# Stick-breaking value blocks that hold high and low part side by side, and another order of the memory heads

### What does this kernel compute?

```python
def one_block(args):                       # stick-breaking, one block of 128 queries
    q_blk, blk = args
    q_pos = blk * SB_BLOCK + jnp.arange(SB_BLOCK)
    mask = key_pos[None, :] < q_pos[:, None]
    z = jnp.einsum('bhqd,bhkd->bhqk', q_blk, kf)
    log_beta = jax.nn.log_sigmoid(z)
    log_rem = jnp.where(mask, jax.nn.log_sigmoid(-z), 0.0)
    later = lax.cumsum(log_rem, axis=3, reverse=True) - log_rem
    w = jnp.where(mask, jnp.exp(log_beta + later), 0.0)
    return jnp.einsum('bhqk,bhkd->bhqd', w, vf)

def memory_cross_attention(x, mem, w_q, w_kv, w_o):
    q = (x @ w_q).reshape(B, S, MEM_HEADS, MEM_HEAD_DIM)
    kv = (mem @ w_kv).reshape(B, MEM_LEN, 2, MEM_HEADS, MEM_HEAD_DIM)
    k, v = kv[:, :, 0], kv[:, :, 1]
    s = jnp.einsum('bshd,bmhd->bhsm', q, k) * (MEM_HEAD_DIM ** -0.5)
    p = jax.nn.softmax(s, axis=-1)
    o = jnp.einsum('bhsm,bmhd->bshd', p, v).reshape(B, S, D_MODEL)
    return o @ w_o
```

### What does the change do?

The value tile of a pair holds, for every key block and head, 64 columns of the high part and 64 of the low part side by side, so a matmul takes 128 weight columns and writes 128 rows: the product with the high part in the first 64 rows, with the low part in the other 64. `sb_values` makes one pass over the key blocks with the high part of the turned weights and a second with their low part (the product low by low, which was left out, is now included). Two more ScalarE copies per pair of steps and head bring the lower rows to `sb_low`, and VectorE adds them (`fold`). In the memory heads chunk 2 of the next head goes ahead of the first turn of the probabilities, chunk 3 between the two turns, and the accumulators are taken in another order.

```diff
--- before.py
+++ after.py
@@ -107,13 +107,12 @@
             far_hi, far_lo = sb(st, "far_hi", [P, 16, HALF], F32R), sb(st, "far_lo", [P, 16, HALF], F32R)
         x_hi = sb(ctx, "x_hi", [P, KT, SEQ], F32R)
         x_lo = sb(ctx, "x_lo", [P, KT, SEQ], F32R)
-        sq_hi, sq_lo, sk_hi, sk_lo, sv_hi, sv_lo, beta = [], [], [], [], [], [], []
+        sq_hi, sq_lo, sk_hi, sk_lo, sv, beta = [], [], [], [], [], []
 
         def stick_set(stack, j):
             for to, name in ((sq_hi, "sq_hi"), (sq_lo, "sq_lo"), (sk_hi, "sk_hi"), (sk_lo, "sk_lo")):
                 to.append(sb(stack, f"{name}{j}", [P, SEQ], F32R))
-            for to, name in ((sv_hi, "sv_hi"), (sv_lo, "sv_lo")):
-                to.append(sb(stack, f"{name}{j}", [P, QT, P], F32R))
+            sv.append(sb(stack, f"sv{j}", [P, QT, 2, 2, SB_DIM], F32R))
             beta.append(sb(stack, f"beta{j}", [P, 2, SEQ]))
 
         with ExitStack() as st:
@@ -170,7 +169,8 @@
                 stick = sb(s2, "stick", [P, 2, SEQ + 1])
                 wT_hi, wT_lo = sb(s2, "wT_hi", [P, 2, SEQ], F32R), sb(s2, "wT_lo", [P, 2, SEQ], F32R)
                 vT = sb(s2, "vT", [P, SEQ])
-            for pieces in (sq_hi, sq_lo, sk_hi, sk_lo, sv_hi, sv_lo, beta):
+                sb_low = sb(s2, "sb_low", [P, 2, 2 * P])
+            for pieces in (sq_hi, sq_lo, sk_hi, sk_lo, sv, beta):
                 pieces.reverse()
             gate_sb = sb(st, "gate_sb", [P, EARLY, SEQ])
             with ExitStack() as s2:
@@ -261,6 +261,7 @@
         acc_saved, acc_back = sem("acc_saved"), sem("acc_back")
         w_ready, wt_ready, wt_hi, wt_split, sbo_ready, sbo_stored = (
             sem(n) for n in ("w_ready", "wt_ready", "wt_hi", "wt_split", "sbo_ready", "sbo_stored"))
+        sb_folded = sem("sb_folded")
         sbo_hi_done, sbo_split, branch_summed = sem("sbo_hi_done"), sem("sbo_split"), sem("branch_summed")
 
         mem_loaded, mem_hi_done, mem_split = sem("mem_loaded"), sem("mem_hi_done"), sem("mem_split")
@@ -802,21 +803,23 @@
 
             def sb_values(g, hd):
                 p, qt = divmod(g, QT)
-                pe.wait_ge(wt_split, 2 * g + hd + 1)
+                pe.wait_ge(wt_hi, 2 * g + hd + 1)
                 if hd == 0:
                     if g == 0:
                         pe.wait_ge(unit_drained[1], U_SB // 2 + 2)
                     elif qt == 0:
                         pe.wait_ge(sv_split, p)
                     if g and qt % 2 == 0:
-                        pe.wait_ge(sbo_stored, g)
+                        pe.wait_ge(sbo_stored, 2 * g)
                 c0 = hd * 2 * P + qt % 2 * P
-                out = aux[0:SB_DIM, 2, c0:c0 + P]
-                v = slice(hd * SB_DIM, (hd + 1) * SB_DIM)
+                out = aux[:, 2, c0:c0 + P]
                 for b in range(qt + 1):
-                    keys = slice(b * P, (b + 1) * P)
-                    x = triple(out, sv_hi[p % 2][:, b, v], sv_lo[p % 2][:, b, v], wT_hi[:, hd, keys], wT_lo[:, hd, keys],
-                               b == 0, b == qt)
+                    pe.matmul(out, sv[p % 2][:, b, hd, :, :].rearrange("p a d -> p (a d)"), wT_hi[:, hd, b * P:(b + 1) * P],
+                              start=b == 0, stop=False, skip_group_check=True)
+                pe.wait_ge(wt_split, 2 * g + hd + 1)
+                for b in range(qt + 1):
+                    x = pe.matmul(out, sv[p % 2][:, b, hd, :, :].rearrange("p a d -> p (a d)"),
+                                  wT_lo[:, hd, b * P:(b + 1) * P], start=False, stop=b == qt, skip_group_check=True)
                 if qt % 2 and hd:
                     x.then_inc(sbo_ready, 1)
 
@@ -1009,14 +1012,13 @@
                 scores(1)
                 if more:
                     mem_chunk(h + 1, 1, u, 1).then_inc(unit_ready, 1)
+                    u = free_unit(base, XU, h, 1)
+                    mem_chunk(h + 1, 2, u, 0)
                 turn_p(0)
                 if more:
-                    u = free_unit(base, XU, h, 2)
-                    mem_chunk(h + 1, 2, u, 0)
+                    mem_chunk(h + 1, 3, u, 1).then_inc(unit_ready, 1)
                 turn_p(1)
-                values(0, 1 if more else 0)
-                if more:
-                    mem_chunk(h + 1, 3, u, 1).then_inc(unit_ready, 1)
+                values(0, 2 if more else 0)
                 values(1, 3 if more else 1)
                 if more:
 
@@ -1262,7 +1264,8 @@
             act.wait_ge(unit_ready, U_SB + 3)
             act.activation(vT[:], unit[:, 0, :], ACT.Copy).then_inc(unit_drained[0], 1)
             act.wait_ge(unit_ready, U_SB + 4)
-            act.activation(sv_hi[0][:].rearrange("p b d -> p (b d)"), unit[:, 1, :], ACT.Copy).then_inc(sv_hi_done, 1)
+            act.activation(sv[0][:, :, :, 0, :], unit[:, 1, :].rearrange("p (b h d) -> p b h d", h=2, d=SB_DIM), ACT.Copy
+                           ).then_inc(sv_hi_done, 1)
 
             def read_z(g, hd):
                 n = (g % QT + 1) * P
@@ -1303,8 +1306,8 @@
                     split_w(g - 1, 1)
                 if p and qt == 1:
                     act.wait_ge(v_turned, p)
-                    act.activation(sv_hi[p % 2][:], aux[:, 0:2, :].rearrange("p b (t d) -> p (b t) d", d=P), ACT.Copy
-                                   ).then_inc(sv_hi_done, 1)
+                    act.activation(sv[p % 2][:, :, :, 0, :], aux[:, 0:2, :].rearrange(
+                        "p b (t h d) -> p (b t) h d", h=2, d=SB_DIM), ACT.Copy).then_inc(sv_hi_done, 1)
                 if g < STEPS:
                     read_z(g, 1)
                     if g in FILL_ENDS:
@@ -1312,15 +1315,20 @@
                 if g and g % 2 == 0:
                     pair, two = (g - 1) // QT, (g - 1) % QT // 2
                     act.wait_ge(sbo_ready, g // 2)
+                    if g > 4:
+                        act.wait_ge(sb_folded, g // 2 - 2)
                     for hd in range(2):
-                        act.activation(sb_out[hd * SB_DIM:(hd + 1) * SB_DIM, pair, two * 2 * P:(two + 1) * 2 * P],
-                                       aux[0:SB_DIM, 2, hd * 2 * P:(hd + 1) * 2 * P], ACT.Copy).then_inc(sbo_stored, 1)
-
-            act.wait_ge(sbo_stored, 8 * SB_PAIRS)
+                        rows, cols = slice(hd * SB_DIM, (hd + 1) * SB_DIM), slice(hd * 2 * P, (hd + 1) * 2 * P)
+                        act.activation(sb_out[rows, pair, two * 2 * P:(two + 1) * 2 * P], aux[0:SB_DIM, 2, cols], ACT.Copy
+                                       ).then_inc(sbo_stored, 1)
+                        act.activation(sb_low[rows, (g // 2 - 1) % 2, :], aux[SB_DIM:P, 2, cols], ACT.Copy
+                                       ).then_inc(sbo_stored, 1)
+
+            act.wait_ge(sbo_stored, 16 * SB_PAIRS)
             for n in range(KT):
                 act.dma_start(acc[:, n, :], ret_branch[n]).then_inc(acc_back, 16)
             for k in range(4):
-                act.wait_ge(sbo_stored, 8 * SB_PAIRS)
+                act.wait_ge(sb_folded, 4 * k + 4)
                 act.activation(sbo_hi[:, k, :], sb_out[:, k, :], ACT.Copy).then_inc(sbo_hi_done, 1)
             for j in range(4):
                 n = EARLY + j
@@ -1478,14 +1486,14 @@
                 if more:
                     keys(h, base)
                 split_p(0)
+                if more:
+                    mem_values(h, base + 1, 1)
                 split_p(1)
                 if not more:
                     early_split(range(3))
-                store(0, 1 if more else 0)
+                store(0, 2 if more else 0)
                 if not more:
                     early_split(range(3, 6))
-                if more:
-                    mem_values(h, base + 2, 0)
                 store(1, 3 if more else 1)
                 if more:
                     queries_and_v(h, base + 4)
@@ -1837,8 +1845,8 @@
             dve.wait_ge(qk_hi, 2)
             dve.tensor_tensor(sk_lo[0][:], unit[:, 1, :], f32(sk_hi[0][:]), ALU.subtract).then_inc(unit_drained[1], 1)
             dve.wait_ge(sv_hi_done, 1)
-            dve.tensor_tensor(sv_lo[0][:].rearrange("p b d -> p (b d)"), unit[:, 1, :],
-                              f32(sv_hi[0][:].rearrange("p b d -> p (b d)")), ALU.subtract).then_inc(unit_drained[1], 1)
+            dve.tensor_tensor(sv[0][:, :, :, 1, :], unit[:, 1, :].rearrange("p (b h d) -> p b h d", h=2, d=SB_DIM),
+                              f32(sv[0][:, :, :, 0, :]), ALU.subtract).then_inc(unit_drained[1], 1)
 
             def mask_z(g):
                 n = (g % QT + 1) * P
@@ -1872,6 +1880,12 @@
                                              in1=f32(sq_hi[j][:, half(hf)]), op0=ALU.mult, op1=ALU.subtract
                                              ).then_inc(fill_drained, 1)
 
+            def fold(e):
+                pair, two = divmod(e, QT // 2)
+                dve.wait_ge(sbo_stored, 4 * e + 4)
+                r = sb_out[:, pair, two * 2 * P:(two + 1) * 2 * P]
+                dve.tensor_tensor(r, r, sb_low[:, e % 2, :], ALU.add).then_inc(sb_folded, 1)
+
```

(8 more changed lines are left out.)

### What does the profiler show before the change?

The page is one execution under the profiler, slowest core; times in us unless marked ns, Lnnn a source line. Parts: engine busy times, 40 slices in busy tenths (PEclk is TensorE's granted clock), DMA queues, the critical chain, the costliest instruction groups (busy, mean ns, idle before and its releaser), DMA issues. The chain is left out here.

```text
span 2140.1 us, 25998 instructions
## 1 busy us (share of the span) xinstructions
PE 2021.9 (94%) x10096; PEld 1663.2 (78%) x10096; DVE 990.7 (46%) x1106; ACT 706.2 (33%) x1083; POOL 988.4 (46%) x543
## 2 busy tenths in 40 slices
PE   7999999999999999998978998979999999999986
PEld 6888888788877777886858886857888888888866
DVE  5557475500056665325382224268445544411646
ACT  2323223301045555311152223054343333332344
POOL 4132232333434454445856452867455545544422
PEclk9999999999999999999979999999999999999998
DMA  5021120122100000311112110122222222354442
GB/s 181 30 86 43 57 78 29 49 78 69 69 21 21 21 30 21 119 41 48 39 60 79 59 59 21 38 106 92 89 74 84 79 89 79 120 204 138 131 159 94
DMA packets 54229, 159.76 MB, mean 75 GB/s; under 512 B 5632, under 2 KB 11904, under 8 KB 53120
## 3 DMA queue, kind: packets, MB, share of 16 engines
q1 hardware_dynamic: 47344, 134.47, 19.1%
q10 hardware_dynamic: 6800, 24.12, 3.0%
HBM read 134.45 MB, written 24.12 MB: 74 GB/s over the span
## 5 line engine op out<-in xcount | busy, mean ns | idle before, releaser
L483 POOL TENSOR_TENSOR w_hi<-w_raw,one 128x1024 fp32r<-128x1024 f32 x70 | 133.3, 1904 | 524.2 <-PE unit L667 524.2
L667 PE MATMUL unit<-x_lo,w_hi 128*128 128x512 f32 x752 | 295.0, 392 | 12.8 <-POOL w_lo L497 11.7
L671 PE MATMUL unit<-x_hi,w_hi 128*128 128x512 f32 x752 | 293.6, 390 | 0.0
L673 PE MATMUL unit<-x_hi,w_lo 128*128 128x512 f32 x752 | 293.6, 390 | 0.0
L486 POOL TENSOR_TENSOR w_lo<-w_raw,w_hi 128x1024 fp32r<-128x1024 f32 x70 | 173.9, 2485 | 5.5
L667 PEld LDWEIGHTS unit<-x_lo,w_hi 128*128 128x128 f32 x752 | 141.7, 188 | 43.9 <-POOL w_lo L497 11.7
L673 PEld LDWEIGHTS unit<-x_hi,w_lo 128*128 128x128 f32 x752 | 141.6, 188 | 29.8
L671 PEld LDWEIGHTS unit<-x_hi,w_hi 128*128 128x128 f32 x752 | 141.8, 189 | 29.3
L624 POOL TENSOR_TENSOR beta<-beta,stick 128x128 f32<-128x128 f32 (+7 forms) x64 | 77.1, 1205 | 150.4 <-DVE stick L1853 150.4
L1853 DVE TENSOR_TENSOR_SCAN stick<-stick 128x128 f32<-128x128 f32 (+7 forms) x64 | 106.3, 1662 | 49.8 <-ACT stick L1271 49.8
L667 PE MATMUL unit<-a_lo,w_hi 128*128 128x512 f32 x256 | 102.8, 401 | 9.7 <-DVE a_lo L1916 9.7
(11 more groups left out here) (518 smaller groups left out, 5533.5 us busy)
## 6 DMA issues: line engine op xcount, KB each, us to landing
w_raw<-stream SPq DMA_DIRECT2D x141, 512.0 KB, 3.5
w_next<-stream SPq DMA_DIRECT2D x34, 512.0 KB, 4.0
hidden_store<-hidden SPq DMA_DIRECT2D x22, 512.0 KB, 2.7
h_raw<-hidden_store SPq DMA_DIRECT2D x44, 256.0 KB, 3.8
rope_sb<-rope ACTq DMA_DIRECT2D x8, 1024.0 KB, 6.7
w_next<-stream SPq DMA_DIRECT2D x12, 384.0 KB, 3.3
acc<-xT ACTq DMA_DIRECT2D x8, 512.0 KB, 10.2
ret_branch<-acc ACTq DMA_DIRECT2D x8, 512.0 KB, 2.6
```

The lines of the kernel that those rows point to most:

```text
L483: pool.tensor_tensor(w_hi[s][:, 0:width], w_raw[:, s, 0:width], one[:].to_broadcast([P, width]), ALU.mult).then_inc(w_hi_done, 1)
L667: x = pe.matmul(out, w_hi[s][:, wk], lo[:, k, cols], start=first, stop=False, skip_group_check=True)
L671: pe.matmul(out, w_hi[s][:, wk], hi[:, k, cols], start=False, stop=False, skip_group_check=True)
L673: last = pe.matmul(out, w_lo[s][:, wk], hi[:, k, cols], start=False, stop=(k == kts - 1), skip_group_check=True)
```

### How long did it take before?

| what | value |
|---|---|
| median time (3 runs) | 2136.45 us |
| the profiled execution: its time / span in the profile | 2141.96 us / 2140.1 us |
| TensorE matmul busy over the span | 2021.9 us (94%) |
| TensorE weight load busy | 1663.2 us (78%) |
| VectorE / ScalarE / GpSimd busy | 990.7 / 706.2 / 988.4 us |
| stick-breaking steps, 601 to 882 us: TensorE / VectorE / ScalarE / GpSimd busy | 264.73 / 172.82 / 143.30 / 138.55 us of 281 |

### Did it help?

Run time went up by 0.52%.

The changed kernel takes 2148.69 us, the median of five runs (2144.7 to 2154.11), against 2137.54 us before: a ratio of 1.0052, 95% interval 1.0038 to 1.0066, so 11.2 us slower (8.1 to 14.1). The profiled execution, 2154.11 us, is the longest of the five and has the lowest granted clock, 0.978; the shortest has 0.984.

The account below looks back on a forecast made before the run. TensorE was taken to set the pace in stick-breaking, with a little waiting in the memory heads. 2136.45 + 11.6 (wider weights) - 3 (earlier high part) + 1 (copies, additions) - 4 (memory heads) gave about 2142 us, range 2134 to 2149.

Parts of the forecast that it names:

- the step of the new shape: Stick-breaking values: 128-column weights under 128 moving columns start 0.11 us apart, as the retention values do, against 0.06 before.
- 1.3 us saved in each of three heads: Memory heads: the moved chunk fills part of the 2.65 us idle, the rest staying a GpSimd wait; 4 us saved together.
- 3 us given back by starting with the high part: Stick-breaking: high parts no longer wait for the low part; 3 of the first value matmul's 5.7 us wait taken off.
- the copies' 1 us: Stick-breaking: 32 further ScalarE copies and 16 VectorE additions may delay the next turn in short steps; 1 us added.
- its largest term: Stick-breaking values on TensorE: 2 x 288 matmuls at 0.11 us replace 3 x 288 at 0.06, about 11.6 us more.
- The forecast's other side: Stick-breaking: wide weights load behind moving data, values cost 34.6 us, 17 less, about 2113 us; faster by over 0.2%: 0.10.

### Why the forecast held, and which term of it did not

**Main cause.** In the stick-breaking stage TensorE is busy 264.73 of 281 us, and the change replaced 864 value matmuls that start 0.06 us apart by 576 that start 0.11 us apart. A third fewer instructions take 576 x 0.11 = 63.4 us where they took 51.8, 11.5 us more: they carry the product low by low along, and so load a third more weight columns (576 x 128 against 864 x 64). With the stick-breaking part alone the kernel took 2152.31 us against 2139.27 (ratio 1.0066); its value matmuls, first to last, span 287 us in the trace against 276 before. Two further runs show that the width of the weights is the cause. With 128 weight columns as the only change to the kernel before, still three matmuls per block, the step went from 0.06 to 0.11 us and the time up by 41.7 us (37 to 46), where 864 x 0.05 = 43 were expected; the granted clock was 1.00 in 680 to 840 us, half of that stage, so a fallen clock did not make the step. With the new stage narrowed to 64 weight columns (the product with the low part of the values left out) the step fell back to 0.06 us and 12.8 us of time went away. With the additional copies and additions left out the time did not fall (2156.51 us). The moving data does not set the step of the wide weights: in the kernel before, 128x128 weights under 256 moving columns start 0.12 us apart, hardly more than the 0.11 us under 128. Timeline of TensorE before, projections in a memory head:

```profile
1198.09 0.28 PE L667 MATMUL unit<-mem_lo,w_hi 128*128 128x256 f32 x1
1198.21 0.28 PE L671 MATMUL unit<-mem_hi,w_hi 128*128 128x256 f32 x1
```

Wider weights also write 128 rows in place of 64; the runs change both together.

The Trainium skill gives the time of a weight load as the number of its columns over 1.2 in ns (TensorE: Matmul & The Clock Gate, section LDWEIGHTS (loading the stationary operand)): by it, as an estimate, 107 ns for 128 columns and 53 ns for 64. The traces agree, with steps of 0.11 and 0.06 us, though a load's own record lasts 0.19 us for 128 columns and 0.14 for 64, and no run here tells whether the load or the 128 moving columns set the 0.06 us.

**The price was legible before the change.** The forecast took the step of the new shape from the retention stage of the same trace, where 128x128 weights meet 128 moving columns and start 0.11 us apart. The new matmuls start 0.11 us apart too. The busy time of the records would have misled: a record of the new kind lasts 0.28 us and an old one 0.22, so 576 x 0.28 = 161 us against 864 x 0.22 = 190 us would have promised a gain.

**The memory heads: right in size, and only in part in mechanism.** The forecast said that GpSimd's split would limit the moved chunk, with 1.3 us saved in each of three heads, 4 in all. With the memory heads' new order alone the kernel took 2135.01 us against 2139.27, 4.3 us less. The wait of 2.65 us for the probabilities became waits of 1.72 and 0.91 us for GpSimd's weights; the first was foreseen, the second was not, and together they are nearly as long as the old one. What was gained is the slow stretch behind the gap: the first turn takes 1.04 us where it took 1.92. The forecast had seen that slow turn but did not say how its 1.3 us was made up, so that it came out this close is partly luck.

**The step that failed: 3 us given back by starting with the high part.** The wait of 5.7 us for the low part was read as time of which an earlier start would save 3. With the products of the high part first as the only change to the kernel before, the time was 2138.74 us against 2139.05 (ratio 0.9997, 0.9988 to 1.0006). TensorE came to the next turn earlier and waited there for GpSimd's product (1.3 us) and still for VectorE's low part (4.0 us in place of 5.7). In all, TensorE sat idle 15.5 us before the values and turns where it had been 16.0: the wait moved along the chain of ScalarE, VectorE and GpSimd, and that chain had not become shorter. With 0 in place of 3 and the copies' 1 us, which no run could resolve, kept, the sum is 2145 to 2146 us, nearer to the 2148.69 measured. The forecast of 2142 us, 5.5 us slower, was right in direction and in its largest term, but half of the 11.2 us measured, and the time is only just inside its range of 2134 to 2149.

**The forecast's other side.** Had the wide loads hidden behind the moving data at 0.06 us per matmul, 2113 us were named. The loads don't hide, as the step of 0.11 us shows. That figure was too low as well: with the new stage narrowed to 64 columns and a step of 0.06 us, the heads' order as before, the kernel took 2139.52 us, as long as before. TensorE then waits 10.4 us for GpSimd's product and the stage's granted clock is 0.97, so the 17 us that two matmuls at 0.06 us take off TensorE did not show in the time.

**What stays open.** The stick-breaking part alone costs 13.0 us (11 to 17 by the interval) and the sum explains 11.5. The remainder is within what the runs spread; the granted clock differs between executions (0.978 to 0.984 over the five runs of the changed kernel, 2154.11 to 2144.7 us). The traces show one place where it differs, the last step of the stage, whose turn waits 2.46 us for the low part. The lines below, one stretch of 4 us each (engines, clock and DMA as in the last section) are first of the changed kernel, then of the stick-breaking part alone:

```profile
892.00:896.00 4.00, 4.00 (x17) 3.71 (x17) 0.00 (x0) 1.27 (x4) 0.76 (x1) 0.50 0.00 0
...
892.00:896.00 4.00, 4.00 (x19) 3.31 (x18) 0.88 (x1) 1.43 (x4) 3.68 (x2) 1.00 0.36 115
```

In the profiled execution of the changed kernel the clock stayed at 0.50 until 899 us, in that of the stick-breaking part alone until 889: 10 us more at half speed, some 5 us of time by estimate. It is as long in the traces of the run without copies and additions and of the kernel before with 128 weight columns, and short or absent in the four traces with 64 weight columns. Whether the fuller stage itself keeps the clock down longer was not tested.

### What carries over to other kernels?

Price a matmul by the distance between starts in the trace, for its exact weight width and moving columns, not by its record's duration or by the count of instructions: joining two 64-column weights into one of 128 saves nothing where the moving side has only 128 columns, as one wide load cost about two narrow ones (0.11 against 0.06 us). Before counting a wait as a gain, look for the next wait on the same chain: here it took up the time that an earlier start had won. And when a gap can't be closed, making it shorter can still pay if the engine keeps its clock across it.

### What did the runs show of the hardware that was not expected?

In the memory heads two short gaps cost less than one long gap of the same total length. Busy time of the engines in stretches of 2 us around the gap, before the change (PE, PEld, DVE, ACT, POOL; then the granted clock of TensorE, share and rate of DMA):

```profile
1202.00:1204.00 2.00, 0.22 (x1) 0.23 (x2) 2.00 (x5) 0.83 (x3) 0.79 (x1) 0.97 0.05 14
1204.00:1206.00 2.00, 2.00 (x11) 2.00 (x11) 1.55 (x6) 0.26 (x1) 0.00 (x0) 0.50 0.82 248
1206.00:1208.00 2.00, 2.00 (x14) 2.00 (x14) 1.21 (x1) 0.76 (x1) 1.89 (x1) 0.68 0.00 0
1208.00:1210.00 2.00, 2.00 (x21) 2.00 (x19) 0.02 (x1) 0.00 (x0) 1.97 (x1) 1.00 0.00 0
```

and after it, over the gap of 1.72 us:

```profile
1214.00:1216.00 2.00, 0.59 (x5) 0.39 (x4) 2.00 (x1) 2.00 (x9) 2.00 (x1) 1.00 0.00 0
1216.00:1218.00 2.00, 1.70 (x14) 1.70 (x15) 2.00 (x4) 0.29 (x1) 1.41 (x2) 1.00 0.27 49
```

After 2.65 us without work TensorE ran at 0.50, the 1.2 GHz level, and was back at 1.00 some 4 us later; after 1.72 us it stayed at 1.00, the 2.4 GHz level. All three heads show it: the first turn takes 1.87, 1.92 and 1.94 us before, 1.04, 1.03 and 1.03 after. So do the other runs: in the six traces with the old order the wait of 2.65 us brought the clock to 0.50 in all 18 heads, and in the two with the new order the wait of 1.72 us did so in none of six.

The length of a gap alone does not settle it. The wait of 2.46 us before the last turn of the stick-breaking stage was followed by a clock of 0.50 in the kernel before, and by 1.00 in the run with the memory heads' new order alone, whose code in that stage is the same. The timeline of TensorE, first of the kernel before, then of that run:

```profile
873.00 1.94 PE L792 MATMUL aux<-ident,beta 128*128 128x128 f32 x8 [2.46 <-DVE wT_lo L1859]
...
873.07 1.06 PE L792 MATMUL aux<-ident,beta 128*128 128x128 f32 x8 [2.46 <-DVE wT_lo L1858]
```
